# A two-layer diffusion block on one core: the transposes of a pair are taken ahead of the next pair's scores

## The chip, the core and the metric

The kernel runs on 1 core of one Trainium2 chip. The time is that of the device for the whole program, in microseconds (us), as the median of several runs. "TensorE" is PE in the profile, VectorE is DVE, ScalarE is ACT, GpSimd is POOL and SyncE is SP.

## What is computed

The reference is a block of two layers over 512 latent tokens and 256 context tokens of width 1024, in fp32. Each layer is an attention-like mixer and a SwiGLU network. The change touches only the two attentions, whose cores are:

```python
# layer 0: window attention with a sink, 8 heads, 128 queries against up to 3 neighbour blocks and the context
s_loc = jnp.einsum('bhgnqd,bhnkd->bhgnqk', qb, kb).astype(jnp.float32) * scale
s_ctx = jnp.einsum('bhgnqd,bhld->bhgnql', qb, kc).astype(jnp.float32) * scale
p = jax.nn.softmax(jnp.concatenate([s_loc, s_ctx, sink_l], axis=-1), axis=-1)
o = (jnp.einsum('bhgnqk,bhnkd->bhgnqd', p[..., :nk].astype(v.dtype), vb)
     + jnp.einsum('bhgnql,bhld->bhgnqd', p[..., nk:nk + L].astype(v.dtype), vc))
...
# layer 1: neighbourhood attention with a position bias, 16 heads
s = jnp.where(col_ok, s + bias[None], NEG)
p = jax.nn.softmax(jnp.concatenate([s_loc, s_ctx], axis=-1), axis=-1)
```

Around them stand the projections, in layer 0 a gated linear attention (GLA) after the window attention, the output projection and the feed-forward products. None of that is changed.

## The kernel before, in words

The whole program is written out by hand, one instruction stream for each engine, with semaphores between them. An engine takes its instructions in the order in which they are written, and `wait_ge` makes it wait for another engine.

An attention is cut into **pairs**. A pair `p` is one tile of 128 queries and two heads, `x` = 0 and 1. Layer 0 has 24 pairs (`attention_pairs`): four at each of six query tiles. A query tile sees 4, 5, 5, 4, 2 and 2 key tiles of 128 in that order, so pairs 0 to 3 and 12 to 15 have 4 key tiles ("4-tile pairs"), pairs 4 to 11 have 5, and pairs 16 to 23 have 2. Layer 1 has 32 pairs with 4 key tiles each. These are the steps of a pair:

- **scores** (TensorE, L1611): queries times keys for both heads, into PSUM. In layer 0 each head has one place for its scores, so scores of pair p wait until VectorE has read those of p-1. In layer 1 there are two places, and they wait for p-2.
- **maximum** (VectorE, L1167, then L1172 or L1175): for each head one pass adds mask or bias, writes the sum to `prob` and takes the row maximum; a small instruction turns the two maxima into the shift `negm`.
- **softmax** (ScalarE, L818): the exponential of each head in place in `prob`, with the row sums. The first waits for `negm`.
- **turns** (TensorE, L1632): 4 transposes of each head (2 in the 2-tile pairs) into PSUM bank 4 (x = 0) and bank 5 (x = 1), against the identity. Those of a head wait for its exponential. In a 5-tile pair two more transposes (L1639) go into bank 4, and wait until ScalarE has emptied it.
- **evacuate** (ScalarE L807 for x = 0 and L810 for the fifth tile, VectorE L1185 for x = 1): the transposed probabilities go back to SBUF (tiles `rope`, `xs` or `prob_t`).
- **values** (TensorE, L1667): transposed probabilities times values for both heads.
- **norms** (TensorE, L1679, after every second pair): spreads the reciprocals of the row sums over a bank; ScalarE (L826), VectorE (L1209) and again ScalarE and VectorE then finish the two pairs (a chunk).

Each engine has its own loop over `p`. TensorE takes scores of p, turns of p-1 and values of p-2 in the order that the change touches. ScalarE takes, per step, evacuate p-1, part of a finished chunk, softmax p and another part of a finished chunk. VectorE takes maximum p, then the reciprocals, evacuate p-1 and its part of a finished chunk. GpSimd (L683) makes the bias of pair p in layer 1 as soon as VectorE has used that of p-1.

The start is special. In layer 0 the scores of pair 0 go ahead of the last projection unit (`in0_unit(14)`), in layer 1 they go into the middle of the context's value projection; ScalarE empties that work's banks between softmax 0 and its next step. After layer 0's attention TensorE goes on with the GLA's gates (L1743), after layer 1's with the output projection, which waits for all chunks.

Of the kernel before, what the change touches and what calls it, by code (L numbers as in the profile page):

```python
# [189 lines left out]
def key_runs(layer, t, x):  # L190

    if layer == 1:
        near, at = [], 2 * P * x
        for first, n in near_runs(t):
            near.append((at, CH * first, CH * n))
            at += CH * n
        return near + [(2 * P, SEQ, CTX)] if x == 0 else [(0, SEQ, CTX)] + near
    runs = []
    for at, u in enumerate(window_keys(t)):
        if runs and at * P % 512 and runs[-1][1] + runs[-1][2] == u * P and u != LT:  # L200
            runs[-1] = (runs[-1][0], runs[-1][1], runs[-1][2] + P)
        elif runs and at * P % 512 and u == LT + 1:
            runs[-1] = (runs[-1][0], runs[-1][1], runs[-1][2] + P)
        else:
            runs.append((at * P, u * P, P))
    return runs


def build(nc, a, out):
# [23 lines left out]
    with ExitStack() as ctx:  # L233
# [96 lines left out]
        def ps(bank, lo, hi, p0=0, p1=P):  # L330

            return PS[p0:p1].rearrange("p b n -> p (b n)")[:, bank * 512 + lo:bank * 512 + hi]
# [205 lines left out]
        def s_cols(layer, p):  # L538
            return len(window_keys(PAIRS[layer][p][0])) * P if layer == 0 else 4 * P

        def fifths(layer, p):

            return sum(s_cols(0, i) > 4 * P for i in range(p + 1)) if layer == 0 else 0
# [5 lines left out]
        def scores_bank(layer, p, x):  # L549

            return 2 * x if layer == 0 else 2 * x + p % 2
# [877 lines left out]
        def _(pe):  # L1429
            readers = {}  # L1430

            def claim(*banks):

                for b in banks:
                    for s, v in readers.pop(b, ()):
                        pe.wait_ge(s, v)

            def read_by(banks, *who):
                for b in banks:
                    readers[b] = who  # L1440
# [151 lines left out]
            def attention(layer, start):  # L1592
# [4 lines left out]
                def scores(p):  # L1597
                    t, g, f = pairs[p]
                    n = s_cols(layer, p)
                    banks = [[scores_bank(layer, p, x) + i for i in range(-(-n // 512))] for x in range(2)]  # L1600
                    claim(*banks[0], *banks[1])
                    runs = [key_runs(layer, t, x) for x in range(2)]
                    for i in range(len(runs[0])):
                        for x in range(2):
                            rows = slice(64 * x, 64 * x + 64)
                            if layer == 0:
                                q, kk = a_q[rows, f, t * P:(t + 1) * P], a_k[rows, f // 2]
                            else:
                                q, kk = c_q[rows, 4 * g + f, t * P:(t + 1) * P], c_k[rows, 4 * g + f]
                            at, col, width = runs[x][i]  # L1610
                            mm = pe.matmul(ps(scores_bank(layer, p, x), at, at + width), q, kk[:, col:col + width],  # L1611
                                           start=at % 512 == 0, stop=i == len(runs[x]) - 1, skip_group_check=True)
                            if i == len(runs[x]) - 1:
                                mm.then_inc((at_sa, at_sb)[x], 1)
                    for x in range(2):
                        read_by(banks[x], (at_r, 2 * (q0 + p) + x + 1))

                def probs(p, x, j):

                    t = pairs[p][0]  # L1620
                    if layer == 0:
                        return prob[:, p % 2, x, j * P:(j + 1) * P]
                    at = (j + 2 * x) % 4 * P
                    return prob[:, p % 2, x, at:at + P]

                def turns(p):
                    n = s_cols(layer, p) // P
                    for x in range(2):
                        pe.wait_ge(at_p, 2 * (q0 + p) + x + 1)
                        claim(4 + x)  # L1630
                        for j in range(min(n, 4)):
                            mm = pe.transpose(ps(4 + x, j * P, (j + 1) * P), probs(p, x, j), ident[:])  # L1632
                        (mm.then_inc(at_ta, 1) if x == 0 else mm.then_inc(at_tb, 1))
                    read_by((4,), (at_ea, q0 + p + 1))
                    read_by((5,), (at_eb, q0 + p + 1))
                    if n > 4:
                        claim(4)
                        for x in range(2):
                            mm = pe.transpose(ps(4, x * P, (x + 1) * P), probs(p, x, 4), ident[:])  # L1639
                        mm.then_inc(at_t5, 1)  # L1640
                        read_by((4,), (at_e5, fifths(layer, p)))
# [11 lines left out]
                def values(p):  # L1653
                    t, g, f = pairs[p]
                    bank, at = 6 + (c0 + p // 2) % 2, P * (p % 2)
                    if p % 2 == 0:
                        claim(bank)
                    if layer == 1 and g == 0 and f == 0 and 0 < t < LT - 1:
                        pe.wait_ge(v_mixed, 2 * t)
                    pe.wait_ge(at_ea, q0 + p + 1)  # L1660
                    pe.wait_ge(at_eb, q0 + p + 1)
                    if fifths(layer, p):
                        pe.wait_ge(at_e5, fifths(layer, p))
                    n = s_cols(layer, p) // P
                    for j in range(n):
                        for x in range(2):
                            mm = pe.matmul(ps(bank, at, at + P, 64 * x, 64 * x + 64), value_tile(p, x, j),  # L1667
                                           turned_probs(layer, p)[:, x, j * P:(j + 1) * P], start=j == 0,
                                           stop=j == n - 1, skip_group_check=True)
                            if j == n - 1:  # L1670
                                mm.then_inc(at_o, 1)

                def norms(c):
                    bank = 6 + (c0 + c) % 2
                    pe.wait_ge(at_rinv, c0 + c + 1)
                    for i in range(2):
                        for x in range(2):
                            r = sm[:, (c0 + c) % 2, 3, 2 * i + x:2 * i + x + 1]
                            mm = pe.matmul(ps(bank, (2 + i) * P, (3 + i) * P, 64 * x, 64 * x + 64),  # L1679
                                           bass.AP(r.tensor, r.offset, [list(r.ap[0]), [0, 64]]), ident[:],  # L1680
                                           start=True, stop=True, skip_group_check=True)
                            mm.then_inc(at_rr, 1)
                    read_by((bank,), (at_on, c0 + c + 1))

                n_pairs = len(pairs)
                for p in range(n_pairs + 2):
                    if p == 0:
                        start(lambda: scores(0))
                    elif p < n_pairs:
                        scores(p)  # L1690
                    if 1 <= p <= n_pairs:
                        turns(p - 1)
                    if p >= 2:
                        values(p - 2)
                        if p % 2 == 1:
                            norms(p // 2 - 1)
# [34 lines left out]
            for i in range(14):  # L1731
# [3 lines left out]
                modulation_rows(mod_hooks.get(("in0", i), ()))  # L1735
            pe.wait_ge(rope_done, 6)
            attention(0, lambda first: (first(), in0_unit(14)))


# [143 lines left out]
            def context_values(first_scores):  # L1883
# [3 lines left out]
                for i in range(CT):  # L1887
                    read_by((4 + 2 * i, 5 + 2 * i), (v_act, NT + LT + i + 1))

            attention(1, context_values)  # L1890
            claim(*range(8))
            pe.wait_ge(at_lo, ALL_CHUNKS)
# [34 lines left out]
```

## Time and profile before

| | us |
|---|---|
| median of 3 runs | 1900.88 (1900.79 to 1901.15) |
| the profiled execution's own time | 1901.63 |
| its span in the trace | 1899.8 |
| TensorE busy | 1765.1 (93% of the span) |
| VectorE busy | 546.5 (29%) |
| ScalarE busy | 660.8 (35%) |
| GpSimd busy | 597.6 (31%) |

The span is what the trace covers; the execution's own time is 1.8 us more. The chain that ended last has 64% of the span on TensorE. The mean granted TensorE clock of the core is 0.959 of full speed. In the trace the attention of layer 0 runs from about 246 to 336 us, that of layer 1 from about 1328 to 1449 us.

### The profile page before, as it was taken

Reading aid. Unit: us, or ns where it says so; the run is one execution under the profiler, and the core shown is the slowest. Engines: PE = TensorE matmul, PEld = TensorE weight load, DVE = VectorE, ACT = ScalarE, POOL = GpSimd, SP = SyncE. Lnnn points to the kernel's source line nnn. Section 1 sums busy time; section 2 is a strip of 40 time slices with the busy share of each in tenths; the row PEclk is TensorE's granted clock in tenths of the full one; section 3 lists DMA queues with packets and bytes.
Section 4 is the critical chain, followed back from the end, with each engine's and each line's share of the span. In section 5 each row is a group of like instructions: output and inputs, shape, how many; then the busy total and the mean of one; then the engine's idle time right before and its main releaser. Section 6 shows DMA issues by size and latency. Waiting matters only on the chain.

```text
span 1899.8 us, 26709 instructions
## 1 busy us (share of the span) xinstructions
PE 1765.1 (93%) x10718; PEld 1451.1 (76%) x10718; DVE 546.5 (29%) x1057; ACT 660.8 (35%) x1145; POOL 597.6 (31%) x426
## 2 busy tenths in 40 slices
PE   4899999778999999999999999999999799999996
PEld 2787877567787778777789987887787588788875
DVE  2211047641442101110276542002673411011103
ACT  3321257412453212222255434223674433222221
POOL 1222200013653343333130004332543344444442
PEclk8899999678999999999999999999999799999998
DMA  8256400001336424652465663634101133333331
GB/s 329 60 153 197 144 12 2 1 2 56 111 100 196 157 80 137 205 179 89 131 191 151 182 189 100 113 78 124 44 2 31 48 90 99 90 99 93 96 100 56
DMA packets 208150, 204.97 MB, mean 108 GB/s; under 512 B 10950, under 2 KB 179356, under 8 KB 208028
## 3 DMA queue, kind: packets, MB, share of 16 engines
q1 hardware_dynamic: 195064, 162.25, 28.5%
q10 hardware_dynamic: 12964, 41.01, 6.8%
q8 instruction: 86, 1.41, 0.3%
q14 instruction: 36, 0.29, 0.1%
HBM read 201.14 MB, written 2.10 MB: 107 GB/s over the span
## 4 chain that ended last, share of the span: by engine, by line
PE 64%; DVE 3%; ACT 2%; issue 2%; POOL 1%; ACTq 0%; DVEq 0%; POOLq 0%
PE ps L1450 35%; PE ps L1474 22%; PE ps L1611 2%; PE ps L1667 2%; PE ps L1632 2%; PE ps L1518 1%; ACT w_hi L728 1%; DVE x_res L1079 0%; DVE x_res L512 0%; DVE full L1051 0%; POOL w_lo L453 0%; DVE w_lo L453 0%; PE ps L1553 0%; PE ps L1679 0%; PE ps L1543 0%
## 5 line engine op out<-in xcount | busy, mean ns | idle before, releaser
L453 POOL TENSOR_TENSOR w_lo<-w_raw,w_hi 128x1024 fp32r<-128x1024 f32 (+1 forms) x203 | 482.5, 2379 | 920.6 <-ACT w_hi L728 920.4
L1450 PE MATMUL ps<-h_hi,w_hi 128*128 128x512 f32 (+1 forms) x1520 | 506.8, 353 | 16.8 <-DVE w_lo L453 8.6
L1450 PE MATMUL ps<-h_hi,w_lo 128*128 128x512 f32 (+1 forms) x1520 | 502.0, 350 | 0.0
L1450 PE MATMUL ps<-h_lo,w_hi 128*128 128x512 f32 (+1 forms) x1520 | 501.0, 349 | 0.0
L728 ACT ACTIVATE w_hi<-w_raw 128x1024 fp32r<-128x1024 f32 (+1 forms) x277 | 288.9, 1044 | 386.7 <-PE ps L1474 368.7
L1450 PEld LDWEIGHTS ps<-h_hi,w_hi 128*128 128x128 f32 x1520 | 276.8, 190 | 68.9 <-issue 24.7
L1450 PEld LDWEIGHTS ps<-h_hi,w_lo 128*128 128x128 f32 x1520 | 276.3, 190 | 37.3
L1450 PEld LDWEIGHTS ps<-h_lo,w_hi 128*128 128x128 f32 x1520 | 276.2, 190 | 36.6
L453 DVE TENSOR_TENSOR w_lo<-w_raw,w_hi 128x1024 fp32r<-128x1024 f32 x74 | 98.6, 1333 | 274.4 <-ACT w_hi L728 274.3
L1134 DVE TENSOR_TENSOR hid_f<-silu_g,ps 128x512 f32<-128x512 f32 (+1 forms) x66 | 39.4, 597 | 398.0 <-PE ps L1450 397.7
L1474 PE MATMUL ps<-w_hi,hid_hi 128*128 128x512 f32 x440 | 140.5, 401 | 8.0 <-ACT mod_row L737 3.0
L1474 PE MATMUL ps<-w_hi,hid_lo 128*128 128x512 f32 x440 | 139.9, 399 | 0.0
L1474 PE MATMUL ps<-w_lo,hid_hi 128*128 128x512 f32 x440 | 139.6, 398 | 0.0
L789 ACT ACTIVATE hid_hi<-hid_f 128x512 fp32r<-128x512 f32 (+1 forms) x66 | 37.0, 561 | 248.2 <-DVE hid_f L1134 248.2
L1474 PE MATMUL ps<-w_hi,h_hi 128*128 128x512 f32 (+1 forms) x352 | 106.1, 383 | 15.3 <-POOL w_lo L453 5.0
L1474 PEld LDWEIGHTS ps<-w_hi,hid_hi 128*128 128x128 f32 x440 | 83.5, 191 | 29.7 <-issue 9.6
L1474 PE MATMUL ps<-w_lo,h_hi 128*128 128x512 f32 (+1 forms) x352 | 104.4, 378 | 0.0
L1474 PE MATMUL ps<-w_hi,h_lo 128*128 128x512 f32 (+1 forms) x352 | 104.3, 378 | 0.0
L1474 PEld LDWEIGHTS ps<-w_lo,hid_hi 128*128 128x128 f32 x440 | 83.6, 190 | 20.5
L1474 PEld LDWEIGHTS ps<-w_hi,hid_lo 128*128 128x128 f32 x440 | 83.4, 190 | 20.4
L785 ACT ACTIVATE silu_g<-ps 128x512 f32<-128x512 f32 (+1 forms) x66 | 34.5, 523 | 170.7 <-PE ps L1450 170.7
L1474 PEld LDWEIGHTS ps<-w_hi,h_hi 128*128 128x128 f32 x352 | 65.9, 191 | 30.3 <-issue 12.7
(179 smaller groups left out, 1710.7 us busy)
## 6 DMA issues: line engine op xcount, KB each, us to landing
w_raw<-in_w_ffn_in SPq DMA_DIRECT2D x132, 512.0 KB, 3.8
w_raw<-in_w_ffn_out SPq DMA_DIRECT2D x66, 512.0 KB, 3.6
mod_raw<-in_w_mod ACTq DMA_DIRECT2D x39, 512.0 KB, 5.3
w_raw<-in_na_w_in SPq DMA_DIRECT2D x32, 512.0 KB, 3.8
mod_early<-in_w_mod ACTq DMA_DIRECT2D x29, 512.0 KB, 4.7
mod_early<-in_w_mod SPq DMA_DIRECT2D x19, 512.0 KB, 10.3
w_raw<-in_ab_w_out SPq DMA_DIRECT2D x16, 512.0 KB, 3.6
w_raw<-in_ab_w_in SPq DMA_DIRECT2D x13, 512.0 KB, 4.1
```

The costliest lines, as they stand in the source:

```text
L453: eng.tensor_tensor(w_lo[:, u % RING, 0:width], w_raw[:, u % RAW, 0:width], w_hi[:, u % RING, 0:width].bitcast(F32), ALU.subtract).then_in ...
L728: act.activation(w_hi[:, u % RING, 0:width], w_raw[:, u % RAW, 0:width], ACT.Copy).then_inc(w_hi_done, 1)
L785: act.activation(silu_g[:, f % 2, 0:width], ps(2 * (f % 2), 0, width), ACT.Silu)\
L789: act.activation(hid_hi[:, j * width:(j + 1) * width], hid_f[:, f % 2, 0:width], ACT.Copy)\
L1134: dve.tensor_tensor(hid_f[:, f % 2, 0:width], silu_g[:, f % 2, 0:width], ps(2 * (f % 2) + 1, 0, width), ALU.mult).then_inc(ff_full, 1)
L1450: mm = pe.matmul(o[0], sta(x, o), mov(y, o), start=first and n == 0, stop=last and n == 2)
L1474: mm = pe.matmul(o, act(x, k, t), w[y][:, c:c + n], start=k == 0 and (x, y) == ("hi", "hi") and first_in_bank(name, i, c), stop=k == n_uni ...
L1518: mm = pe.matmul(ps(bank, 0, 256, 32 * g, 32 * g + 32), c_pad[:, k, :], mod_place(m)[:, 256 * g:256 * g + 256], start=k == 0, stop=k == KT ...
L1611: mm = pe.matmul(ps(scores_bank(layer, p, x), at, at + width), q, kk[:, col:col + width], start=at % 512 == 0, stop=i == len(runs[x]) - 1, ...
L1632: mm = pe.transpose(ps(4 + x, j * P, (j + 1) * P), probs(p, x, j), ident[:])
L1667: mm = pe.matmul(ps(bank, at, at + P, 64 * x, 64 * x + 64), value_tile(p, x, j), turned_probs(layer, p)[:, x, j * P:(j + 1) * P], start=j ...
```

## The change

In the loop over pairs on TensorE, the call of `turns(p - 1)` comes ahead of `scores(p)` and no longer behind it. Everything else, the loops of the other engines included, stays as it was.

```diff
                 for p in range(n_pairs + 2):
                     if p == 0:
                         start(lambda: scores(0))
-                    elif p < n_pairs:
-                        scores(p)
                     if 1 <= p <= n_pairs:
                         turns(p - 1)
+                    if 0 < p < n_pairs:
+                        scores(p)
                     if p >= 2:
                         values(p - 2)
                         if p % 2 == 1:
```

TensorE at the start of layer 0's attention, from the end of `in0_unit(14)`. `a_k,a_q` are scores, `ident,prob` transposes, `rope,a_v` and `xs,a_v` values, `ident,sm` norms. Before:

```order
L1450 MATMUL ps<-h_hi,w_lo 128x256
L1611 MATMUL ps<-a_k,a_q 128x256 x4
L1632 MATMUL ps<-ident,prob 128x128 x8
L1611 MATMUL ps<-a_k,a_q 128x256 x4
L1632 MATMUL ps<-ident,prob 128x128 x8
L1667 MATMUL ps<-rope,a_v 64x128 x8
```

After:

```order
L1450 MATMUL ps<-h_hi,w_lo 128x256
L1632 MATMUL ps<-ident,prob 128x128 x8
L1611 MATMUL ps<-a_k,a_q 128x256 x4
L1632 MATMUL ps<-ident,prob 128x128 x8
L1611 MATMUL ps<-a_k,a_q 128x256 x4
L1667 MATMUL ps<-rope,a_v 64x128 x8
```

The rows of scores 1 and 2 have changed places with the transposes of pairs 0 and 1. Values of pair 0 stay in their place.

TensorE in layer 0 at the first two 5-tile pairs, where the fifth tiles' transposes (L1639) move with the others. Before:

```order
L1611 MATMUL ps<-a_k,a_q 128x384 x2
L1611 MATMUL ps<-a_k,a_q 128x128 x4
L1632 MATMUL ps<-ident,prob 128x128 x8
L1639 MATMUL ps<-ident,prob 128x128 x2
L1667 MATMUL ps<-xs,a_v 64x128 x8
L1679 MATMUL ps<-ident,sm 64x128 x4
```

After:

```order
L1632 MATMUL ps<-ident,prob 128x128 x8
L1639 MATMUL ps<-ident,prob 128x128 x2
L1611 MATMUL ps<-a_k,a_q 128x384 x2
L1611 MATMUL ps<-a_k,a_q 128x128 x4
L1667 MATMUL ps<-xs,a_v 64x128 x8
L1679 MATMUL ps<-ident,sm 64x128 x4
```

The scores of pair p are now written behind all ten transposes of pair p-1, and only values and norms stand between them and the transposes of pair p.

TensorE in layer 1 at its start (`c_k,c_q` are scores, `prob_t,c_v` values). Before:

```order
L1611 MATMUL ps<-c_k,c_q 128x256 x4
L1632 MATMUL ps<-ident,prob 128x128 x8
L1611 MATMUL ps<-c_k,c_q 128x256 x4
L1632 MATMUL ps<-ident,prob 128x128 x8
L1667 MATMUL ps<-prob_t,c_v 64x128 x8
```

After:

```order
L1632 MATMUL ps<-ident,prob 128x128 x8
L1611 MATMUL ps<-c_k,c_q 128x256 x4
L1632 MATMUL ps<-ident,prob 128x128 x8
L1611 MATMUL ps<-c_k,c_q 128x256 x4
L1667 MATMUL ps<-prob_t,c_v 64x128 x8
```

The same exchange, in each of the 31 steps that have both.

## Rows read from the trace of the kernel before

**Rows 1.** Windows, 1345 to 1450 us: span, busy PE, PEld, DVE, ACT, POOL, clock, DMA

```profile
1345.00:1450.00 105.00, 102.50 (x1190) 87.00 (x1187) 78.20 (x238) 72.84 (x194) 48.23 (x106) 1.00 0.04 12
```

**Rows 2.** Line 1632 (transposes): its engine sat idle before it (us, times) until

```profile
  ACT prob L818: 11.8, 24
```

**Rows 3.** Timeline, layer 1, a pair and norms: start, duration, engine, line

```profile
1388.99 1.13 PE L1611 MATMUL ps<-c_k,c_q 64*128 64x256 f32 x8
...
1390.06 1.09 PE L1632 MATMUL ps<-ident,prob 128*128 128x128 f32 x8
...
1391.08 1.09 PE L1667 MATMUL ps<-prob_t,c_v 128*64 128x128 f32 x16
...
1391.91 0.72 ACT L818 ACTIVATE prob<-prob,negm 128x512 f32<-128x512 f32 x1 [0.29 <-DVE negm L1175]
...
1395.11 0.61 PE L1679 MATMUL ps<-ident,sm 128*64 128x128 f32 x8
```

**Rows 4.** Line 1175 (shift of layer 1): duration in ns, min/median/max

```profile
L1175 DVE TENSOR_SCALAR negm<-raw_max x32: 169/278/2087, 1330.9 to 1442.4; 128x2 f32<-128x2 f32 x32
```

**Rows 5.** Timeline, layer 1: transposes of pair 1, and the end with pair 31

```profile
1340.65 1.36 PE L1632 MATMUL ps<-ident,prob 128*128 128x128 f32 x8 [2.28 <-ACT prob L818]
...
1442.58 0.72 ACT L818 ACTIVATE prob<-prob,negm 128x512 f32<-128x512 f32 x1 [0.57 <-DVE negm L1175]
...
1443.45 1.36 PE L1632 MATMUL ps<-ident,prob 128*128 128x128 f32 x8 [0.17 <-ACT prob L818]
...
1444.73 2.04 PE L1667 MATMUL ps<-prob_t,c_v 128*64 128x128 f32 x32
```

**Rows 6.** Timeline, layer 0: transposes of pair 0, a 4-tile pair

```profile
257.25 1.06 PE L1632 MATMUL ps<-ident,prob 128*128 128x128 f32 x8
...
258.76 1.13 PE L1611 MATMUL ps<-a_k,a_q 64*128 64x256 f32 x8 [0.45 <-DVE raw_max L1167]
...
261.58 0.72 ACT L818 ACTIVATE prob<-prob,negm 128x512 f32<-128x512 f32 x1 [0.46 <-DVE negm L1172]
```

**Rows 7.** Timeline, layer 0: a 5-tile pair

```profile
286.58 1.36 PE L1611 MATMUL ps<-a_k,a_q 64*128 64x384 f32 x12
...
287.87 1.09 PE L1632 MATMUL ps<-ident,prob 128*128 128x128 f32 x8
...
289.21 0.44 PE L1639 MATMUL ps<-ident,prob 128*128 128x128 f32 x2 [0.25 <-ACT rope L807]
...
289.58 1.31 PE L1667 MATMUL ps<-xs,a_v 128*64 128x128 f32 x20
...
289.97 0.82 ACT L818 ACTIVATE prob<-prob,negm 128x640 f32<-128x640 f32 x1
```

**Rows 8.** Timeline, layer 0: 2-tile pairs, the last row is pair 23

```profile
328.83 0.70 PE L1611 MATMUL ps<-a_k,a_q 64*128 64x256 f32 x4
...
330.71 0.51 ACT L818 ACTIVATE prob<-prob,negm 128x256 f32<-128x256 f32 x1
...
331.36 0.93 PE L1632 MATMUL ps<-ident,prob 128*128 128x128 f32 x4
...
332.23 0.66 PE L1667 MATMUL ps<-xs,a_v 128*64 128x128 f32 x8
...
333.25 0.87 PE L1632 MATMUL ps<-ident,prob 128*128 128x128 f32 x4
```

**Rows 9.** Windows at layer 1's start (columns as in Rows 1)

```profile
1338.00:1342.00 4.00, 1.67 (x14) 0.89 (x10) 3.78 (x7) 3.73 (x8) 3.87 (x4) 1.00 0.29 90
1342.00:1346.00 4.00, 4.00 (x29) 2.84 (x29) 0.99 (x4) 1.52 (x4) 3.71 (x5) 0.57 0.12 45
```

**Rows 10.** Timeline: scores and maximum inside the second window, and an idle time elsewhere

```profile
515.46 1.07 PE L1543 MATMUL ps<-ident,xs 128*128 128x128 f32 x8 [1.72 <-DVE xs L1041]
...
1343.53 2.08 PE L1611 MATMUL ps<-c_k,c_q 64*128 64x256 f32 x8
...
1345.85 0.69 DVE L1167 CUSTOM_DVE_ANT_0 prob<-ps,bias_m 128x512 f32<-128x512 f32 x1 [3.01 <-PE ps L1611]
```

## The prediction, as it was made before any run of the changed kernel

> **What bounds the kernel now.** I read the windows first. Over most of layer 1's attention TensorE is busy 102.5 of 105 us at a granted clock of 1.00 [rows 1], VectorE only 78 us and ScalarE 73 us. So in the attentions TensorE's own work is the bound. Next I read the waits of the transposes: in both attentions together they cost TensorE 11.8 us in 24 waits for the exponential [rows 2]. That is little, for 56 pairs. The timeline of one pair shows why. In layer 1 the scores of a pair start at 1388.99, and its first exponential at 1391.91 [rows 3]. The probabilities are wanted only after three more blocks of TensorE work have gone by: the transposes of the pair before, the values of the pair before that (with norms every second time) and the scores of the pair after. So the chain from scores through maximum and exponential to transposes, the **softmax chain**, lies beside about one full pair of TensorE work, and just fits.
>
> **What the change does to that.** No instruction is added or removed, none changes its size, no DMA is moved, and no queue but TensorE's is touched. What moves is the cover. Written behind the transposes of pair p-1, the scores of pair p have only values of p-2 and (every second time) norms between them and the transposes of pair p. Those transposes are in TensorE's queue ahead of every later score, so nothing else can be taken while they wait. A cycle from the transposes of one pair to those of the next then becomes
>
> transposes of p-1, scores of p up to the exponential of p, exponential up to transposes of p.
>
> Values and norms lie inside the second and third part and cost nothing there, as long as they are shorter: values 1.02 (the block has the transposes' duration of 1.09, and those let the next block start 1391.08 less 1390.06 = 1.02 after them) and norms 0.61 [rows 3], together 1.7 us, against a cover of 3.8 us less 1.1 us of scores. If that cover were gone, their 1.7 us would be paid, so there is a reserve of about 1 us.
>
> **Layer 1, the cycle.** Scores to first exponential: 1391.91 less 1388.99 = 2.92 us [rows 3]. The shift took 169 ns at least and 278 ns at the median [rows 4], so in some half of the pairs it is 0.11 more; I take 2.98. First exponential to transposes: at the end of the attention, where nothing covers it, 1443.45 less 1442.58 = 0.87 us. Transposes to whatever follows: 1444.73 less 1443.45 = 1.28 us [rows 5], with the wait for the second head inside. The sum is 2.98 + 0.87 + 1.28 = **5.13 us**. Before, from the transposes of pair 1 to those of pair 31 it was 1443.45 less 1340.65 = 102.8 us for 30 cycles [rows 5], or 3.43 each. Now it is 30 x 5.13 = 153.9 us, so **+51.1 us**. The transposes of pair 1 come no earlier or later than before: their exponential waits for ScalarE, which is emptying the projection's banks. What follows the last transposes is the same as before.
>
> **Layer 0.** The 4-tile pairs: scores to exponential 261.58 less 258.76 = 2.82 us [rows 6], and 0.87 + 1.28 as in layer 1, 4.97 in all. The 5-tile pairs: 289.97 less 286.58 = 3.39; exponential to transposes 0.87 + 0.10, since this exponential takes 0.82 where the other takes 0.72; from transposes to the fifth tiles' 289.21 less 287.87 = 1.34, with ScalarE's evacuation in it, and 0.37 for these [rows 7], 6.07 in all. The 2-tile pairs: 330.71 less 328.83 = 1.88, then 0.65 and 0.87 [rows 8], 3.40 in all. From pair 0 to pair 23 there are 7 cycles of 4, 8 of 5 and 8 of 2 tiles: 34.8 + 48.6 + 27.2 = 110.6 us. Before it was 333.25 less 257.25 = 76.0 us [rows 6, 8], so **+34.6 us**. The transposes of pair 0 can't start earlier than they did, although no scores stand ahead of them: their banks 4 and 5 are also those of the last projection unit, which ScalarE empties at that time. I cost this edit at nothing. At worst for me it gains the 1.1 us of scores there.
>
> **The clock.** TensorE will now sit idle in every cycle: 5.13 less 1.28 of transposes, 1.07 of scores and 1.02 of values [rows 3], that is about 1.75 us, or 1.15 where norms are taken; in a 5-tile cycle also about 1.8. This case's rows hold two such idle times. One of 1.72 us is followed by matmuls at full speed [rows 10]. One of 2.28 us [rows 5], in the attention itself, was followed by a granted clock of 0.57 over 4 us [rows 9], so 3.4 us at the lower level (1.2 GHz), after which it was back at 2.4 GHz with TensorE busy all the time. The new idle times of cycles without norms are near the row that held. There are 23 of them (15 in layer 1; 4 with 4 tiles and 4 with 5 in layer 0); I take half of them as falls, 11. At the lower level the scores took 2.08 us where they take 1.13 [rows 3, 10], so 0.95 more; the transposes are an equal block and would lose about as much. Of a cycle of 5.1 us 3.4 us are at the lower level, so one fall costs 1.9 x 3.4 / 5.1 = 1.2, say **1.1 us**, since values and norms lose theirs inside the idle time. That is **+12 us**, with nothing at one end (all cycles hold, as at 1.72 us) and 1.1 us in each of 54 cycles, 59 us, at the other.
>
> The Trainium skill, "TensorE: Matmul & The Clock Gate", section "HAM oscillation — how this bites in real kernels", puts the penalty of a low clock at half of the throttled time. By that 11 falls would cost 11 x 3.4 / 2 = 19 us where I take 12, and the total would be 7 us more. The rows speak for less here, since a part of the cycle is VectorE's and ScalarE's and doesn't stretch.
>
> **The sum.** 34.6 + 51.1 + 12 = 97.7 us. Against the profiled execution's own 1901.63 us that is 1999.3; the median of the runs is 0.75 us lower, so I say **1999 us**. Both attentions stand wholly on the path: TensorE goes on with work that needs their results, so nothing later takes the loss back.
>
> **The rivals.**
>
> *The chain is exposed but the clock holds.* For it: the idle time of 1.72 us that did no harm. Against it: the cycles come one after the other, each idle for a third of its time. Time: 1900.9 + 34.6 + 51.1 = 1987 us. Chance 0.15.
>
> *The clock stays at its lower level through both attentions.* At that level scores to maximum took 1345.85 less 1343.53 = 2.32 us [rows 10], about 0.95 more than at full speed, and transposes would take some 0.9 more (an estimate from the scores), so a cycle of layer 1 is 7.0 us and the other cycles grow in the same ratio, 1.36. That gives 30 x 7.0 less 102.8 = 107 us and 110.6 x 1.36 less 76.0 = 74 us, so 1900.9 + 181 = 2082 us. Against it: at the lower level TensorE would be busy nearly all the time, and in just that state the clock came back [rows 9]. The Trainium skill, same page, section "Part 4: PE-mode transpose", says that the full clock doesn't engage for transposes; by it this rival would be likelier. The attention of before speaks against that, as a third of its TensorE work is transposes and its clock was 1.00 over 105 us [rows 1]. Chance 0.04.
>
> *It becomes faster.* Transposes first means banks 4 and 5 are emptied earlier, and the waits of 11.8 us [rows 2] go, because the probabilities have long been ready when their transposes come up. This would decide if the softmax chain were shorter than values and norms, 1.0 to 1.7 us. It would give 1900.9 less 11.8 = 1889 us. The chain left after the scores' own 1.1 us is 2.98 + 0.87 less 1.07 = 2.8 us [rows 3, 5], so the point is missed by more than 1 us in every pair. Chance 0.02.
>
> **How the numbers follow.** The forecast (exposed chain, a part of the cycles with a lower clock) has 0.78, the first rival 0.15, the second 0.04, the third 0.02, and 0.01 is for no difference. A measurement of this kernel can tell 0.2%, or 3.8 us, from no change. Faster 0.02, same 0.01, slower 0.97. The range takes in the first rival with 5 us for the sums of rows, so from 1982 us, and upward three to four times the price that I took for the falls, so to 2030 us. The second rival is left out.
>
> **What would show it.** In the profile of the changed kernel the waits of the transposes for the exponential should grow from 11.8 us to some 80 us, in all 50-odd pairs. The chain should pass through VectorE and ScalarE in each pair. Transposes should start 5.1 us apart in layer 1, and about 5.0, 6.1 and 3.4 us apart in layer 0 by 4, 5 and 2 tiles. Stage by stage, all the difference should lie in the two attentions. The granted clock should show short falls there, some ten. I am wrong if the cycles of layer 1 are near 3.4 us, or if the clock is at its lower level for most of an attention.

## The result, and the profile after

The changed kernel took 1996.06 us (median of 4 runs, 1992.81 to 1999.96), beside 1900.84 us for the kernel before in the same comparison: 1.051 times as long, 95% interval 1.0492 to 1.0527.

First the page of the changed kernel: busy time of each engine, the engines' shares of the chain that ended last, and its group of the transposes (busy time, mean ns of one, then the idle time of TensorE ahead of them and what ended it).

```profile
PE 1779.7 (89%) x10718; PEld 1450.4 (73%) x10718; DVE 544.7 (27%) x1057; ACT 658.0 (33%) x1145; POOL 596.7 (30%) x426
...
PE 59%; DVE 5%; issue 4%; ACT 4%; POOL 1%; DVEq 0%; ACTq 0%; POOLq 0%
...
L1632 PE MATMUL ps<-ident,prob 128*128 128x128 f32 x416 | 71.0, 293 | 79.1 <-ACT prob L818 75.8
```

VectorE and ScalarE do the same work as before, but now have 9% of the chain that ended last where they had 5%. TensorE is idle for 75.8 us ahead of transposes, for the exponential.

Next the timeline of one cycle of layer 1 in the changed kernel, from transposes to transposes. It answers to [rows 3].

```profile
1403.31 1.36 PE L1632 MATMUL ps<-ident,prob 128*128 128x128 f32 x8 [1.30 <-ACT prob L818]
...
1404.60 1.25 PE L1611 MATMUL ps<-c_k,c_q 64*128 64x192 f32 x12
...
1406.09 0.69 DVE L1167 CUSTOM_DVE_ANT_0 prob<-ps,bias_m 128x512 f32<-128x512 f32 x1 [2.58 <-PE ps L1611]
...
1406.26 0.61 PE L1667 MATMUL ps<-prob_t,c_v 128*64 128x128 f32 x8
...
1407.43 0.28 DVE L1175 TENSOR_SCALAR negm<-raw_max 128x2 f32<-128x2 f32 x1
...
1407.74 0.72 ACT L818 ACTIVATE prob<-prob,negm 128x512 f32<-128x512 f32 x1 [2.87 <-DVE negm L1175]
...
1408.62 0.66 PE L1632 MATMUL ps<-ident,prob 128*128 128x128 f32 x4 [1.75 <-ACT prob L818]
```

The reader sees the softmax chain without a cover. The scores come at 1404.60, the first exponential 3.14 us later, the transposes 0.88 us after that. The last values are through at 1406.87, so TensorE then waits 1.75 us. The cycle is 5.31 us, where it was 3.43 on average.

The first and last transposes of each layer in the changed kernel, for [rows 5, 6 and 8] (the third row is pair 1, as there):

```profile
256.92 1.06 PE L1632 MATMUL ps<-ident,prob 128*128 128x128 f32 x8 [1.04 <-ACT r_t L906]
...
372.01 0.93 PE L1632 MATMUL ps<-ident,prob 128*128 128x128 f32 x4 [0.81 <-ACT prob L818]
...
1371.19 1.36 PE L1632 MATMUL ps<-ident,prob 128*128 128x128 f32 x8 [3.45 <-ACT prob L818]
...
1533.01 1.36 PE L1632 MATMUL ps<-ident,prob 128*128 128x128 f32 x8 [1.20 <-ACT prob L818]
```

Layer 0's 23 cycles take 115.1 us (76.0 before), layer 1's 30 cycles 161.8 us (102.8 before). The first row also shows that the transposes of pair 0 waited for ScalarE (L906, the last projection's banks), as assumed.

Last the stretches by clock. Two windows of the changed kernel in layer 1 (two cycles, then one), and the long stretch between the attentions, from the last transposes of layer 0 to pair 1 of layer 1:

```profile
1398.01:1408.62 10.61, 7.46 (x81) 5.93 (x81) 5.26 (x17) 4.79 (x14) 3.18 (x8) 1.00 0.01 2
1419.82:1426.53 6.71, 5.52 (x45) 4.49 (x45) 2.56 (x9) 2.40 (x8) 1.58 (x4) 0.75 0.00 0
...
372.01:1371.19 999.18, 927.70 (x5380) 772.94 (x5380) 291.54 (x431) 343.38 (x523) 307.69 (x180) 0.97 0.41 123
```

The same stretch of the kernel before, and of the kernel with the new order in layer 1 alone (it comes in the next section), which runs the program of the kernel before up to layer 1's attention:

```profile
333.25:1340.65 1007.40, 940.40 (x5390) 783.76 (x5388) 292.83 (x432) 344.05 (x523) 307.99 (x180) 0.95 0.41 122
...
333.16:1334.02 1000.86, 929.38 (x5382) 773.54 (x5380) 291.77 (x431) 343.96 (x523) 307.72 (x180) 0.96 0.41 122
```

A cycle at a granted clock of 1.00 takes 5.3 us; one at 0.75 took 6.71. And the stretch between the attentions, in which nothing was changed, took 8.2 us less, with a mean granted clock of 0.97 instead of 0.95. The last row shows that this doesn't need the change: it has the old order in layer 0, and took 1000.9 us at 0.96. The spans of the two profiled executions differ by 39.1 (layer 0) + 59.0 (layer 1) - 0.3 (start) - 8.2 (between) + 1.6 (after 1533.01, against after 1443.45) = 91.2 us, which is 1991.0 less 1899.8.

### The profile page after: what moved, and what is told of

It reads as the page before. It is cut to its first block, busy times and chain, and to the rows that moved or that the text cites. A ratio compares the mean times of both kernels' runs of the same rounds, so it can differ in the third digit from the quotient of the medians.

```text
span 1991.0 us, 26709 instructions
## 1 busy us (share of the span) xinstructions
PE 1779.7 (89%) x10718; PEld 1450.4 (73%) x10718; DVE 544.7 (27%) x1057; ACT 658.0 (33%) x1145; POOL 596.7 (30%) x426
## 4 chain that ended last, share of the span: by engine, by line
PE 59%; DVE 5%; issue 4%; ACT 4%; POOL 1%; DVEq 0%; ACTq 0%; POOLq 0%
PE ps L1450 33%; PE ps L1474 21%; PE ps L1611 2%; ACT prob L818 2%; PE ps L1632 1%; DVE prob L1167 1%; PE ps L1518 1%; ACT w_hi L728 1%; DVE x_res L512 1%; POOL w_lo L453 1%; DVE negm L1175 0%; DVE x_res L1079 0%; DVE full L1051 0%; DVE w_lo L453 0%; PE ps L1553 0%
## 5 line engine op out<-in xcount | busy, mean ns | idle before, releaser
L1450 PEld LDWEIGHTS ps<-h_lo,w_hi 128*128 128x128 f32 x1520 | 275.7, 190 | 36.6
L1632 PE MATMUL ps<-ident,prob 128*128 128x128 f32 x416 | 71.0, 293 | 79.1 <-ACT prob L818 75.8
L818 ACT ACTIVATE prob<-prob,negm 128x512 f32<-128x512 f32 (+2 forms) x112 | 78.2, 699 | 150.9 <-DVE negm L1175 93.0
L1632 PEld LDWEIGHTS ps<-ident,prob 128*128 128x128 f32 x416 | 44.6, 143 | 105.9 <-ACT prob L818 104.2
## 6 DMA issues: line engine op xcount, KB each, us to landing
mod_early<-in_w_mod SPq DMA_DIRECT2D x19, 512.0 KB, 10.2
```

Of the source, the lines that this page charges most:

```text
L818: act.activation(prob[:, p % 2, x, 0:n], prob[:, p % 2, x, 0:n], ACT.Exp, bias=negm[:, c % 2, head:head + 1], scale=SCALE if layer == 0 el ...
L1450: mm = pe.matmul(o[0], sta(x, o), mov(y, o), start=first and n == 0, stop=last and n == 2)
```

## The experiments

The theory: the scores of a pair lost the cover of one block of transposes and one of scores, so the softmax chain is exposed once in each cycle. The rivals: TensorE's own work got dearer; part of the loss comes from other places (banks 4 and 5, evacuations, another stage).

### One layer at a time

The new order in layer 0 alone, and in layer 1 alone (`== 1` and `== 0` exchanged):

```diff
-                    elif p < n_pairs:
+                    elif p < n_pairs and layer == 1:
                         scores(p)
                     if 1 <= p <= n_pairs:
                         turns(p - 1)
+                    if 0 < p < n_pairs and layer == 0:
+                        scores(p)
```

> The new order in layer 0 alone. Exposed chain: layer 0's 23 cycles take 115 us as in the changed kernel (76.0 before), layer 1's 30 cycles stay at 102.8 us, so 1901 + 39 = 1940 us, give or take 5 for the clock in other stages. Rival (part of the loss of one attention comes from the other, by the clock or by loads that are shifted): well off that, and this run's and the next one's differences don't add up to the changed kernel's 95 us.

> The new order in layer 1 alone. Exposed chain: layer 0's cycles stay at 76.0 us, layer 1's 30 cycles take about 160 us, so 1901 + 58 = 1959 us, give or take 5. Rival as in the run before it: the two differences don't add up to 95 us.

Layer 0 alone: 1936.35 us (ratio 1.020, interval 1.0177 to 1.0223), layer 1 alone: 1958.32 us (1.0309, 1.0283 to 1.0336), the kernel before beside them 1899.73 us. That is +36.6 and +58.6, together 95.2 us, as much as the changed kernel's loss. In the traces layer 0's cycles take 116.3 us in the first and 76.0 in the second, layer 1's 102.8 in the first and 161.8 in the second. Each attention pays its own loss, and no effect of one on the other shows.

### Value products twice

In the changed kernel, and in the kernel before. The products are the same both times, the second pass overwrites the first.

```diff
-                    for j in range(n):
-                        for x in range(2):
+                    for again in range(2):
+                        for j in range(n):
+                            for x in range(2):
...
-                            if j == n - 1:
+                                if j == n - 1 and again:
```

> The changed kernel, but each pair's value products are computed twice, the second time over the first: 32 x 1.02 us in layer 1 and some 23 us in layer 0, 55 us more TensorE work in all. Exposed chain: that work falls into the idle time ahead of the transposes, layer 1's cycle stays at 5.1 to 5.3 us, and with the idle time filled the short falls of the clock in the attentions go, so 5 to 12 us faster than the changed kernel, 1984 to 1991 us. Rival (TensorE's own work bounds the changed kernel, the blocks only got slower in the new order): 1996 + 55 = 2051 us.

> The kernel before, with the value products computed twice in the same way. If TensorE's work bounds the attentions of the kernel before, the 55 us show up less the waits of about 12 us that they fill: 1901 + 43 to 55 = 1944 to 1956 us, and layer 1's 30 cycles take 102.8 + 25 to 31 us. Rival (the softmax chain bounds the kernel before as well): near 1901 us.

The changed kernel with the products twice took 1989.88 us, **no more** than the 1996.06 of the changed kernel without them, though TensorE has a second block of values in each of 56 pairs to do. (The two medians are from two comparisons, each against the kernel before. The ratios are 1.0479, interval 1.0456 to 1.0503, and 1.051, interval 1.0492 to 1.0527; they overlap, so that it got 6 us faster isn't shown by the medians alone.) The kernel before with the products twice took 1942.35 us, 42.6 us more than the 1899.73 beside it: layer 0's cycles 93.2 (+17.2), layer 1's 128.8 (+26.0). That is a little under the 43 that I had as the least: in layer 1 the second block made cycles of 3.22 and 3.66 us into ones of 4.10 and 4.53, 0.87 us and not 1.02. So in the attentions TensorE's work is the bound in the kernel before, and it is not in the changed one.

The waits at line 1632 of the changed kernel with the products twice, and a window of it over most of layer 1:

```profile
  ACT prob L818: 97.5, 165
...
1380.00:1520.00 140.00, 121.78 (x1486) 100.45 (x1484) 69.87 (x215) 63.05 (x172) 44.01 (x101) 1.00 0.02 6
```

The same window of the changed kernel:

```profile
1380.00:1520.00 140.00, 101.66 (x1018) 80.04 (x1016) 66.76 (x206) 62.26 (x169) 42.78 (x98) 0.95 0.03 9
```

With 20 us more TensorE work in 140 us the clock stays at 1.00, where it was 0.95, and the cycles are the shorter ones: layer 0's 111.7 us instead of 115.1, layer 1's 157.7 instead of 161.8. That is 7.5 us for the 7 short falls of the clock that the changed kernel has in its cycles and this one has not (3 in layer 0, 4 in layer 1; both kernels have one more at the very start of layer 1, as the kernel before has): **1.1 us for a fall**.

### The cover given back in another way

Transposes stay first, but the scores behind them are those of the pair after:

```diff
                     if p == 0:
                         start(lambda: scores(0))
-                    elif p < n_pairs:
-                        scores(p)
+                        scores(1)
                     if 1 <= p <= n_pairs:
                         turns(p - 1)
+                    if 0 < p < n_pairs - 1:
+                        scores(p + 1)
```

> Transposes of p-1 first as in the change, but the scores behind them are those of pair p+1 and no longer of p (scores of 0 and 1 both ahead of the loop). The scores of a pair then have values, transposes, scores and values of other pairs between them and their own transposes. Exposed chain: the whole loss goes, and with 1.0 to 1.7 us more cover than in the kernel before also its waits of 11.8 us, so 1889 to 1893 us. Rival (transposes ahead of scores cost by themselves, by banks 4 and 5 or by the evacuations' place on VectorE and ScalarE): above 1901 us.

And the order of before, with values and norms moved ahead of the transposes:

```diff
                         scores(p)
-                    if 1 <= p <= n_pairs:
-                        turns(p - 1)
                     if p >= 2:
                         values(p - 2)
                         if p % 2 == 1:
                             norms(p // 2 - 1)
+                    if 1 <= p <= n_pairs:
+                        turns(p - 1)
```

> The order of the kernel before, but values of p-2 and norms come between scores of p and transposes of p-1. The scores of a pair get the values of another pair as additional cover. Exposed chain: the transposes' waits of 11.8 us go for the most part, 1889 to 1896 us. Rival (values now come one block of scores after their transposes, and wait for the evacuation on VectorE behind the maximum): the same time as before or more, with waits at the values in place of those at the transposes.

With the scores two pairs ahead: 1899.20 us against 1896.98 us, ratio 1.0005, interval 0.9994 to 1.0015. The whole loss is gone, with the transposes ahead of the scores as in the change. So the place of the transposes costs nothing by itself; what cost was that the scores had too little behind them. With the values in the middle: 1898.01 us, ratio 1.001, interval 0.9998 to 1.0022.

But neither is faster than the kernel before, and I had expected 1889 to 1896. The cause is in the rows. Who waited for the exponential (line 818), in the kernel before:

```profile
  PEld ps L1632: 9.4, 22
  PE ps L1632: 2.4, 2
```

And a window over layer 1, in the kernel before and with the scores two pairs ahead:

```profile
1345.00:1430.00 85.00, 85.00 (x982) 72.15 (x980) 64.87 (x197) 60.07 (x159) 43.38 (x94) 1.00 0.05 14
...
1345.00:1430.00 85.00, 85.00 (x986) 72.43 (x982) 66.88 (x201) 59.07 (x166) 40.54 (x93) 1.00 0.03 8
```

The 11.8 us of waits [rows 2] are a sum over the weight loader (PEld), which waits beside running matmuls, and the matmuls themselves, which waited 2.4 us, 2.28 of it once [rows 5]. There was almost nothing to win: TensorE is busy in 85.0 of 85 us with the longer cover, and was so before. With the values in the middle 9.6 us of such waits stand at the values instead (line 1667: 4.5, 2.9, 1.1 and 1.1 us for evacuations), as its rival said, at no measurable cost.

### A longer chain

VectorE's pass over the second head made twice, in three kernels: the changed one, the one before and the one with scores two pairs ahead. The result is the same.

```diff
+                        if x == 1:
+                            dve.tensor_tensor_reduce(prob[:, s, x, 0:n], ps(scores_bank(layer, p, x), 0, n), added, 1.0,
+                                                     -3.0e38, ALU.add, ALU.max,
+                                                     raw_max[:, s, x:x + 1]).then_inc(at_again, 1)
+                            dve.wait_ge(at_again, q0 + p + 1)
                         dve.tensor_tensor_reduce(prob[:, s, x, 0:n], ps(scores_bank(layer, p, x), 0, n), added, 1.0,
                                                  -3.0e38, ALU.add, ALU.max, raw_max[:, s, x:x + 1]).then_inc(at_r, 1)
```

> The changed kernel with VectorE's pass over the second head's scores (sum with mask or bias, and maximum) made twice, the same result both times: some 0.65 us more in the softmax chain of a 4-tile pair, 0.8 in a 5-tile and 0.4 in a 2-tile one. Exposed chain: all of it is paid in each of the 53 cycles, 37 x 0.65 + 8 x 0.8 + 8 x 0.4 = 34 us, so 2030 us. Rival (what is exposed is something else, as the evacuations or the order at the banks, and VectorE has room): near 1996 us.

> The kernel before with the same second pass. Its chain of 2.98 + 0.87 us plus 0.65 is 4.5 us from the start of the scores, its cover of scores, transposes, values and scores is 4.2 us, or 4.7 where norms are taken. So a cycle in two pays some 0.3 us: 5 to 10 us in all, 1902 to 1910 us. Rival (the kernel before has no slack at all): 34 us, 1931 us.

> The order with the scores two pairs ahead, with the same second pass. Its cover is 1.0 to 1.7 us longer, so the pass is hidden: 1897 to 1901 us, unless VectorE itself becomes the bound (78 of 105 us busy before, 98 with the pass).

> The changed kernel once more, unchanged, on the same chip as the three before it: attentions at 115 and 167 us from first to last transposes as in its first profile, give or take the clock's falls (1.1 us each); total 1990 to 2000 us.

| kernel | without | with the second pass | difference |
|---|---|---|---|
| changed | 1994.78 (again, beside it) | 2048.82 | +54 |
| before | 1896.86 | 1916.05 | +19 |
| scores two pairs ahead | 1899.20 | 1901.29 | +2 |

The order of the three is what the theory says, from a chain fully exposed over one that just fits to one with a reserve. The sizes are off.

In the **changed kernel** I had expected 34 us. Two windows of it in layer 1, one cycle and then two:

```profile
1455.94:1462.91 6.97, 5.55 (x44) 4.69 (x45) 3.16 (x11) 2.40 (x8) 1.63 (x4) 0.76 0.00 0
1468.74:1480.39 11.65, 7.26 (x80) 5.73 (x80) 6.37 (x21) 4.79 (x14) 3.27 (x8) 1.00 0.00 0
```

A cycle that begins at 1455.94 and has the clock at full speed for only part of it takes 6.97 us; at full speed two cycles take 11.65, or 5.83 each, and others of this kernel 5.93. That is 0.63 us more than the 5.30 of the changed kernel at the same query tiles, as expected, and 19 us for 30 cycles; layer 0 by its full-speed cycles gives some 16 (0.74, about 0.85 and 0.47 us by tiles). The rest is 19 us. In the traces the attentions are 23.2 and 28.1 us longer than in the changed kernel, 16 us more than these two sums, and another 3 us lie outside the attentions. I put the 16 us down to the clock. The idle time in a cycle without norms is now 2.37 us instead of 1.75 (the bracket at the transposes), and the clock was at its lower level for 48 and 41 us of the two attentions, 14 and 12 times 3.4 us, where the changed kernel had 3 and 5 times. A window over layer 1 has 0.90 granted for this kernel, 0.95 for the changed one. No run filled the idle time of this kernel, so its share of the clock is read from the trace and not tested.

In the **kernel before** the second pass cost 19 us and not 5 to 10. A chain of scores to exponential of 3.77 us and 0.87 more makes 4.64 us where I had taken 4.5; its waits at the transposes grew from 11.8 to 27.0 us. Not one cycle in two pays but both kinds, some 0.25 us each: in layer 1 they took 3.46 and 3.93 us, where they took 3.22 and 3.66. Layer 0's cycles took 80.7 us (+4.7), layer 1's 110.7 (+7.9). The other 7 us or so are outside the attentions, within what equal kernels differ by here.

With the **scores two pairs ahead** layer 1's 30 cycles took 102.6 us with the second pass and without it. Layer 0's took 80.0 where they took 75.8, and its scores waited 10.9 us for VectorE's maximum, where they waited 2.5 (loader and matmuls together). There each head has one place for its scores, so the longer cover is no full reserve. The ratio is 1.0025, interval 1.001 to 1.0039, and the time just above the 1897 to 1901 us that I had expected.

The changed kernel again took 1994.78 us, ratio 1.0517, interval 1.0486 to 1.0548, with layer 0's cycles at 116.3 us and layer 1's at 164.0, 2.2 us more than in its first profile. Its clock fell 4 and 6 times in the cycles of the two layers (and once at layer 1's start), where it fell 3 and 4 times in the first.

## Why the prediction was right

**The bound and the cover.** Right: with more TensorE work the kernel before got slower and the changed one did not; the chain through VectorE and ScalarE sets each cycle. Giving the cover back in another way took the whole loss away.

**Layer 0, 110.6 us without falls.** Measured 115.1, and 111.7 with the idle time filled and the clock at full speed, so 1.1 us too little. The 2-tile cycles came out at 3.39 us (3.40 forecast), the 4-tile ones at 5.00 (4.97). The 5-tile ones alternate between 6.07 and 6.28 (6.07): I had left out that ScalarE finishes a part of a chunk after every second exponential before it evacuates bank 4, and the fifth tiles wait for that.

**Layer 1, 153.9 us without falls.** Measured 161.8, and 157.7 with the products twice. This term was sized too small: from scores to exponential I took 2.98 us, and in 16 of the pairs it is 3.14, as the timeline above shows. Their scores come in three pieces of each head, so the maximum starts 1.49 us behind the scores, where it started 1.37 behind them in the pair of [rows 3]; and the shift took its 0.28 us, not the 0.17 of that pair. A full-speed cycle is 5.30 us there, and 5.08 to 5.21 in the others; I had 5.13 for all. The trace of the kernel before has the same 3.14 us in these pairs; I had read a single pair, and that was one of the shortest.

**The clock, 12 us.** The price of a fall was right: 1.1 us forecast, 1.1 measured. Their number, 11, was a guess by halves: the two profiles of the changed kernel have 7 and 10 in the cycles. So the term is 8 to 11 us where I took 12. Single cycles with a fall in them were 0.6 to 1.5 us longer. By the Trainium skill ("TensorE: Matmul & The Clock Gate", "HAM oscillation — how this bites in real kernels", half of the throttled time) a fall of 3.4 us would have cost 1.7. The runs show 1.1, which goes with the reason given in the prediction, that the part of the cycle on VectorE and ScalarE doesn't stretch.

**What follows takes nothing back.** Right for the work, but the stretch between the attentions took 8.2 us less in the profiled execution, which no step of mine had. It is a difference between executions and not one that the change makes, as the row of layer 1 alone shows. In the two attentions the terms that I had too small (4.9 us) and the clock that I had too large (4.5 us in that profile) cancel, which is luck. The profiled execution took 1992.81 us, the least of the four, against my 1999.3 for it; the median is 3 us from the forecast. That is closer than the steps were.

**The rivals.** A clock that holds would have been 1987 us; it fell 7 and 10 times. A clock at its lower level throughout would have been 2082 us; the mean over layer 1 was 0.95. By the Trainium skill ("TensorE: Matmul & The Clock Gate", "Part 4: PE-mode transpose") the full clock doesn't engage for transposes. The trace doesn't agree, and it decides: full-speed cycles here hold their transposes, some 30% of TensorE's work, at a granted clock of 1.00. The faster rival was priced with a wrong reading: 11.8 us of waits were 2.4 us of waiting matmuls, so it had nothing like 12 us to give. The same reading is why "the waits should grow from 11.8 to some 80 us" compared two different things: the row of line 1632 grew to 180.0 us, loader and matmuls together, of which the matmuls have 75.8.

## What to carry to other kernels

In a software pipeline on an engine that works in order, count for each block what stands between it and the block that needs its round trip through the other engines. Here, in layer 1, 4.2 to 4.8 us lay between the start of a pair's scores and its transposes, against a chain of 3.8 to 4.0 us, and moving one block past another took 2 us of that away in each of 53 cycles, without an instruction more. A cheap test of such a case is to add work to the engine that seems to be the bound: if the kernel doesn't get slower, the bound is a chain. And before a wait is called a gain to be had, see who waits in it, the weight loader or the matmul.

## What the runs showed of the hardware

How often TensorE's clock fell, beside the idle time of TensorE in each cycle, in layer 1's 30 cycles and not counting the start: with 1.30 and 1.75 us idle in turn in cycles of 5.3 us it fell 4 times in one profile and 6 times in another of the same kernel; with 1.93 and 2.37 us (second pass of the maximum) 10 times; with 0.43 and 0.88 us (products twice) not at all. Most falls lasted 3.4 us. With the second pass, five of 20 in the two attentions lasted 6.8 or 10.2 us.

The stretch between the attentions, with the same instructions in all these kernels, took 999 us in the changed kernel, 1007 in the one before, 1001 with the new order in layer 1 alone and 1010 with the values in the middle. Equal runs of the kernel before ranged from 1893.26 to 1901.97 us. The traces go with the clock (0.97, 0.95, 0.96 and 0.95 granted), but what decides it was not tried.
